# A two-layer decoder trunk on eight cores: first weight loads placed behind tokens, four banks for own keys and queries, part of the softmax sums on TensorE, and the last down projection ordered by token tile

## The edit

GpSimd issues the first key weights at once, the second and third after 20 and 28 token chunks, and the rest in the loop over units. The own units rotate through four PSUM banks instead of two. In attention, for key tiles 9, 11, 13, ... the sum of the probabilities is a matmul with ones into bank 5 and not an addition on VectorE (10 of 28 and 12 of 32 steps); the gating matmuls of the next head, which used bank 5, now take turns in the three score banks, and the halo sum moves to bank 6 and to a later step. The last down projection of layer 1 holds its 16 weight tiles in 16 buffers of their own and runs token tile by token tile; squares, sum, scale and store of the result follow by tile.

```diff
+RING = [("s", 0), ("s", 1)]
+for _c, (_h, _qi, _kt) in enumerate(STEPS):
+    if _c + 2 < NST:
+        RING.append(("s", _c + 2))
+    if _qi == 1 and _h < 7 and _kt in (12, 18, 24):
+        RING.append(({12: "gate", 18: "t0", 24: "t1"}[_kt], _h + 1))
+RPOS = {u: p for p, u in enumerate(RING)}
+def on_tensor(kt):
+    return kt >= 9 and kt % 2 == 1
...
         def own_unit(u, w, t, ready=None, squares=None):
-            b = u % 2
-            if u >= 2:
-                PE.wait_ge(*rp_v.at(u - 2))
+            b = u % 4
+            if u >= 4:
+                PE.wait_ge(*rp_v.at(u - 4))
...
+    def ring_bank(user):
+        return RPOS[user] % 3
+    def ring_free(user):
+        p = RPOS[user]
+        if p >= 3:
+            kind, x = RING[p - 3]
+            PE.wait_ge(*(ex_s.at(x) if kind == "s" else gs_v.at(x, "add") if kind == "gate" else bt_s.at(x, 0 if kind == "t0" else 1)))
...
         def scores(c):
-            b, hb2 = c % 3, h % 2
+            b, hb2 = ring_bank(("s", c)), h % 2
...
-            if c >= 3:
-                PE.wait_ge(*ex_s.at(c - 3))
+            ring_free(("s", c))
...
         def values(c):
...
+            if on_tensor(kt):
+                if kt == 9 and c > 28:
+                    PE.wait_ge(*dl_s.at(h - 1 + qi, 1 - qi))
+                ins = PE.matmul(PS[5][:, lo:512], onesb[:, :], PT[c % 4][:, lo:512], start=(kt == 9), stop=False, skip_group_check=True)
+            ins.then_inc(*pv_mm.up(c))
...
+        def sums_last(t):
+            t0, n = FT1[t]
+            PE.wait_ge(*sc_g.at("y", t, 15))
+            b = bank(lb_s.at("y", t))
+            KU["sum", "y", t] = b
+            PE.matmul(PS[b][:, 0:n], onesf[:, :], sacc[:, t0:t0 + n], start=True, stop=True).then_inc(*bu_mm.up("sum", "y", t))
+        def down_last():
+            g = NG - 1
+            for t, (t0, n) in enumerate(FT1):
+                for oc in range(16):
+                    if t == 0:
+                        PE.wait_ge(*(wl_ld[0].at("last") if oc < 10 else wl_ld[oc - 9].at()))
...
+                    unit(("down", 1, g, oc, t), None, t0, n, PER, lambda ch, c0, n: aT[:, ch, c0:c0 + n], range(PER), ready, WL[oc])
+                    if oc == 3 and t > 0:
+                        sums_last(t - 1)
+            sums_last(2)
...
+        def result(t, oc):                                   # VectorE
+            t0, n = FT1[t]
+            x = xT(oc)[:, t0:t0 + n]
+            V.wait_ge(*rb_s.at("y", t))
+            V.scalar_tensor_tensor(x, x, gall[:, 4, oc:oc + 1], rB[:, t0:t0 + n], ALU.mult, ALU.mult).then_inc(*yv.up(t, oc))
+        for t, (t0, n) in enumerate(FT1):
+            for oc in range(16):
+                residual(("down", 1, NG - 1, oc, t), oc, t0, n, bf_v.at("down", 1, NG - 2, oc, t))
+                if t > 0 and oc >= 8:
+                    result(t - 1, 2 * oc - 16)
+                    result(t - 1, 2 * oc - 15)
...
     def gpsimd_program():
-        for h in range(8):
+        def load_key(h):
             G.dma_start(out=Wk[h][:, :, :].rearrange("p a b -> p (a b)"), in_=wk_d[h]).then_inc(*wk_ld[h].up())
-        for h in range(8):
+        def load_query(h):
             G.dma_start(out=Wq[h][:, :, :].rearrange("p a b -> p (a b)"), in_=wq_d[h]).then_inc(*wq_ld[h].up())
...
+        load_key(0)
+        for h, n in ((1, 20), (2, 28)):
+            G.wait_ge(*xg_v.at(n))
+            load_key(h)
+        G.wait_ge(*cso_ld.at())
+        table(0)
+        load_key(3)
...
         for u in range(48):
+            if u in (1, 2):
+                table(u)
             rope_add(u)
+            if u < 4:
+                load_key(4 + u)
+            if 6 <= u < 22 and u % 2 == 0:
+                load_query((u - 6) // 2)
```

More of the change, by code:

```diff
@@ L35 @@
 SSCH = [(0, 1, 2), (3, 4, 5), (6, 7, 8), (9, 10, 11), (12, 13), (14, 15), (), ()]
+OWN_U = [(w_, h_, t_) for w_ in range(2) for h_ in range(8) for t_ in range(3)]
+OWN_K = [u for u, (w_, h_, t_) in enumerate(OWN_U) if w_ == 0 and t_ < 2]
 class Signal:
@@ L243, in build_program @@
     saccE = a.take("saccE", [128, 128], F32); e16 = a.take("e16", [128, 16], F32)
+    WL = []
+    for lo, n in ((QT_pos - R0, 6), (58752, 2), (171008, 2), (65536, 6)):
+        a = span(lo)
+        WL += [a.take(f"wl{len(WL) + i}", [128, PER, 128], BF16) for i in range(n)]
     def xT(oc):
@@ L293, in build_program @@
     xe_g, se_g, zr_s, zr_v, z_s, z_v, h1_g, e16_v = (sig("xe_g"), sig("se_g"), sig("zr_s"), sig("zr_v"), sig("z_s"), sig("z_v"), sig("h1_g"), sig("e16_v"))
+    wl_ld = [sig(f"wl_ld{i}", 16) for i in range(7)]
     yv, ys, yg = sig("yv"), sig("ys"), sig("yg")
@@ L311, in build_program @@
                     W.append((wgu_d[(layer * 44 + g * PER + fi) * 2 + gu], 2048))
-            for oc in range(NCH):
+            for oc in range(NCH if layer == 0 or g < NG - 1 else 0):
                 WD[layer, g, oc] = len(W)
@@ L319, in kfi_unit @@
     def kfi_unit(k):
-        return (k // 2) * 3 + k % 2 if k < 16 else 48 + k - 16
+        return OWN_K[k] if k < 16 else 48 + k - 16
     def tensor_program():
@@ L359, in tensor_program @@
         PE.wait_ge(*c_v.at("ones"))
[L360 to L372, removed]
-        for h in range(8):
-            PE.wait_ge(*wq_ld[h].at())
-            for t in range(3):
-                own_unit(24 + h * 3 + t, Wq[h], t)
+        for u, (which, h, t) in enumerate(OWN_U):
+            ready, squares = None, None
+            if u == 0:
+                ready, squares = (lambda ch: xg_v.at(ch)), (0, 6)
+            if u == 1:
+                ready, squares = (lambda ch: xg_v.at(16 + ch)), (16, 7)
+            if u == 2:
+                PE.wait_ge(*xc_v.at())
+                PE.wait_ge(*sq_s.at("C"))
+                for ch in range(NCH):
+                    ins = PE.matmul(PS[5][:, 0:36], onesb[:, :], sqc[:, ch, :], start=(ch == 0), stop=(ch == 15))
+                ins.then_inc(*ss_mm.up("C"))
+            PE.wait_ge(*(wq_ld if which else wk_ld)[h].at())
+            own_unit(u, (Wq if which else Wk)[h], t, ready, squares)
         PE.wait_ge(*ln_s.at(0))
@@ L544, in values @@
                 PE.wait_ge(*pe_s.at(c - 1))
-            PE.matmul(PS[3][:, lo:512], VV[h % 2][:, kt, :], PT[c % 4][:, lo:512], start=(kt == 0), stop=(kt == nkt - 1)).then_inc(*pv_mm.up(c))
+            ins = PE.matmul(PS[3][:, lo:512], VV[h % 2][:, kt, :], PT[c % 4][:, lo:512], start=(kt == 0), stop=(kt == nkt - 1))
+            if on_tensor(kt):
[3 more added lines that the diff above has]
+            ins.then_inc(*pv_mm.up(c))
             if qi == 1 and kt < 24:
@@ L553, in denominator @@
         def denominator(h, qi):
[L554 to L563, removed]
+            PE.wait_ge(*ac_v.at(SIDX[h, qi, 26 + 4 * qi]))
+            PE.matmul(PS[5][:, :], onesf[:, :], acc[qi][:, :], start=False, stop=True, skip_group_check=True).then_inc(*dn_mm.up(h, qi))
         PE.wait_ge(*rp_v.at(95))
@@ L584, in attention @@
             if qi == 1:
-                if kt == 8:
+                if kt == 25:
                     PE.wait_ge(*hd_v.at(h))
-                    PE.wait_ge(*dl_s.at(h, 0))
-                    PE.matmul(PS[5][:, 0:17], onesf[:, :], acch[:, :], start=True, stop=True).then_inc(*hn_mm.up(h))
+                    PE.matmul(PS[6][:, 440:457], onesf[:, :], acch[:, :], start=True, stop=True).then_inc(*hn_mm.up(h))
                 if h < 7:
                     if kt == 12:
-                        PE.wait_ge(*hr_v.at(h))
-                        gates(h + 1, 5)
+                        ring_free(("gate", h + 1))
+                        gates(h + 1, ring_bank(("gate", h + 1)))
                     if kt == 18:
-                        choose(h + 1, 5)
+                        ring_free(("t0", h + 1))
+                        choose(h + 1, ring_bank(("t0", h + 1)))
                     if kt == 24:
-                        choose_halo(h + 1, 5)
+                        ring_free(("t1", h + 1))
+                        choose_halo(h + 1, ring_bank(("t1", h + 1)))
             sample_tensor(c)
@@ L651, in back @@
         ring = {"k": 0}
-        bank_free[0:8] = [ex_s.at(NST - 3), ex_s.at(NST - 2), ex_s.at(NST - 1), pe_s.at(NST - 1), ce_v.at(71), dl_s.at(7, 1),
+        bank_free[0:8] = [ex_s.at(NST - 1), ex_s.at(NST - 1), ex_s.at(NST - 1), pe_s.at(NST - 1), ce_v.at(71), dl_s.at(7, 1),
                           ha_v.at(7), dat_s.at()]
@@ L660, in bank, with unit @@
             return b
-        def unit(key, i, t0, n, nch, rhs, order=range(16), ready=None):
+        def unit(key, i, t0, n, nch, rhs, order=range(16), ready=None, wl=None):
+            wt = WB[i % 4] if wl is None else wl
             KU[key] = ring["k"]
@@ L667, in unit @@
                     PE.wait_ge(*ready(ch))
-                ins = PE.matmul(PS[b][:, 0:n], WB[i % 4][:, ch, :], rhs(ch, t0, n), start=(j == 0), stop=(j == nch - 1))
+                ins = PE.matmul(PS[b][:, 0:n], wt[:, ch, :], rhs(ch, t0, n), start=(j == 0), stop=(j == nch - 1))
```

(151 more changed lines are left out.)

## What the kernel has to compute

```python
D_MODEL, D_FF, SEQ, DEPTH = 2048, 5632, 4096, 2        # 8 heads of 128, MoBA blocks of 256 keys, top 3
for layer in range(DEPTH):
    h = rmsnorm(x, norm_mix[layer])
    if layer == 0:
        # q, k, v, gates and conv input = h @ w_in ; rope(q), rope(k)
        # attention over the 3 best past blocks and the own block, and a gated convolution of 3 taps
        mix = concat([moba_attention(q, k, v), gate_b * conv(gate_c * x_conv)]) @ w_o
    else:
        mix = pooled(h) @ w_pool * pool_scale
    x = x + mix
    h = rmsnorm(x, norm_ffn[layer])
    x = x + (silu(h @ w_gate) * (h @ w_up)) @ w_down
y = x * rsqrt(mean(x * x) + eps) * norm_final
```

## Baseline

| what | value |
|---|---|
| time, median of 3 runs (lowest to highest) | 3702.7 us (3699.25 to 3703.53) |
| the profiled execution: its time, its span on the slowest core | 3699.4 us, 3698.4 us |
| TensorE busy, VectorE busy, ScalarE busy, GpSimd busy | 90%, 45%, 23%, 35% of the span |
| 0 to 40 us: TensorE busy, DMA share | 0.59 us, 0.98 |
| 40 to 100 us: TensorE busy, DMA share | 23.10 us, 0.86 |
| 0 to 110 us: share of the 16 DMA engines held by the weight loads of GpSimd's queue (8.39 MB), by SyncE's queue (11.91 MB) | 46.9%, 36.3% |
| last wait for a token chunk on the chain of waits ends at | 99.1 us |
| next run of matmuls on that chain starts at | 109.75 us |
| 48 matmuls of three units (32 of 512 columns, 16 of 36) | 7.47 us or 9.16 us |
| 1000 to 1560 us (attention): TensorE, VectorE busy, granted clock | 455.8 us, 435.7 us, 0.92 |
| addition of 512 probabilities a partition on VectorE (L1206) | 801 ns each, 464 of them |
| from 3648.7 us on: 16 stores of the result, 514 KB each | 8.4 MB in about 37 us |
| final scaling on VectorE, 1,028 columns (L1395) | 2954 ns (5 of them), 1626 ns (6) |

### Profiler output for the unedited kernel

One profiled execution on the slowest core, in us unless ns is written; L12 is line 12 of the kernel. 1 busy time (PEld: TensorE's weight loads), 2 busy tenths in 40 slices (PEclk: granted clock), 3 DMA queues, 4 the chain that ended last, 5 costly groups with the idle time before them and its releaser, 6 DMA issues.

```text
span 3698.4 us, 60959 instructions; the slowest of 8 cores (3689.3 to 3698.4 us)
## 1 busy us (share of the span) xinstructions
PE 3322.1 (90%) x20778; PEld 1959.6 (53%) x20778; DVE 1676.3 (45%) x2888; ACT 837.3 (23%) x1551; POOL 1289.1 (35%) x1317
## 2 busy tenths in 40 slices
PE   2789999987778878899999999999979999999995
PEld 0334344433344434466666666666556666666663
DVE  1446688786887877622232222322342322223224
ACT  1203444313334434432101000011441010010112
POOL 1221788884841221333212212123442122121234
PEclk9899999998889989999999999999989999999997
DMA  9324655546532432564454444444334544545445
GB/s 187 133 48 141 199 195 190 187 149 166 144 97 69 97 81 52 93 140 75 75 78 74 70 81 73 77 74 67 57 55 72 81 75 71 84 72 79 74 70 119
DMA packets 164675, 371.71 MB, mean 101 GB/s; under 512 B 50172, under 2 KB 67712, under 8 KB 162712
## 3 DMA queue, kind: packets, MB, share of 16 engines
q0 software_dynamic: 78176, 260.11, 36.3%
q1 hardware_dynamic: 83168, 105.97, 9.6%
q10 hardware_dynamic: 3032, 1.73, 0.2%
HBM read 509.92 MB, written 38.22 MB: 148 GB/s over the span
## 4 chain that ended last, share of the span: by engine, by line
PE 76%; DVE 9%; issue 7%; POOL 3%; DMA 2%; ACT 2%; ACTq 1%; DVEq 0%; SPq 0%; POOLq 0%
PE ps L668 53%; PE ps L336 3%; PE ps L423 3%; PE ps L500 3%; PE ps L425 3%; PE ps L436 2%; DVE acc L1206 2%; PE ps L395 2%; PE ps L529 1%; PE ps L530 1%; PE ps L545 1%; DMA xst<-x_ab 1%; DVE bmax L1057 1%; ACTq L785 1%; DVE t L1045 1%
## 5 line engine op out<-in xcount | busy, mean ns | idle before, releaser
L668 PE MATMUL ps<-xgB,wb 128*128 128x348 bf16 (+2 forms) x8448 | 1242.3, 309 | 9.1 <-ACT xgB L962 8.5
L668 PEld LDWEIGHTS ps<-xgB,wb 128*128 128x128 bf16 x8448 | 821.2, 97 | 428.8 <-issue 10.6
L668 PE MATMUL ps<-aT,wb 128*128 128x348 bf16 (+2 forms) x4224 | 619.7, 309 | 0.0
L668 PEld LDWEIGHTS ps<-aT,wb 128*128 128x128 bf16 x4224 | 409.8, 97 | 208.6
L989 ACT ACTIVATE fsg<-ft 128x348 f32<-128x348 f32 (+2 forms) x264 | 129.6, 492 | 1539.2 <-DVE ft L1343 1537.5
L1576 POOL TENSOR_TENSOR fsr<-fsg,rB 128x348 f32<-128x348 f32 (+2 forms) x264 | 240.9, 913 | 633.7 <-ACT fsg L989 371.4
L500 PE MATMUL ps<-xgA,wb 128*128 128x352 bf16 (+1 forms) x1152 | 321.8, 324 | 123.3 <-DVE YC L1171 67.6
L1206 DVE TENSOR_TENSOR acc<-acc,PT 128x512 f32<-128x512 f32 (+3 forms) x464 | 371.8, 801 | 100.2 <-ACT PT L930 77.1
L1057 DVE TENSOR_REDUCE bmax<-ps 128x2 f32<-128x512 f32 (+1 forms) x528 | 347.6, 674 | 131.1 <-PE ps L436 81.3
L1343 DVE TENSOR_TENSOR ft<-ps,rB 128x348 f32<-128x348 f32 (+2 forms) x264 | 136.6, 518 | 497.9 <-PE ps L668 470.3
L930 ACT ACTIVATE PT<-ps 128x512 bf16<-128x512 f32 x480 | 273.4, 576 | 369.9 <-PE ps L530 253.8
(11 more groups left out here) (278 smaller groups left out, 3467.0 us busy)
## 6 DMA issues: line engine op xcount, KB each, us to landing
wb<-wgu POOLq DMA_DIRECT2D x176, 512.0 KB, 5.6
wb<-wd POOLq DMA_DIRECT2D x128, 352.0 KB, 4.5
xst<-x_past SPq DMA_DIRECT2D x96, 256.0 KB, 5.0
wb<-wc POOLq DMA_DIRECT2D x24, 512.0 KB, 6.4
xst<-x_ab SPq DMA_DIRECT2D x32, 256.0 KB, 5.1
v_scr<-vb SPq DMA_DIRECT2D x64, 128.0 KB
KT<-kt_scr SPq DMA_DIRECT2D x8, 1024.0 KB, 7.4
VV<-v_scr SPq DMA_DIRECT2D x8, 1024.0 KB, 14.1
```

The costliest lines, as they stand in the source:

```text
L668: ins = PE.matmul(PS[b][:, 0:n], WB[i % 4][:, ch, :], rhs(ch, t0, n), start=(j == 0), stop=(j == nch - 1))
```

## A guess before measuring

Three places bound differently: DMA engines at the start, VectorE emptying the convolution's bank in attention, norm and stores at the end. Savings of 71 + 20 + 27 = 118 us gave 3585 us, range 3545 to 3630.

## On the chip

Change in run time: -2.9%.

| | before | changed |
|---|---|---|
| ratio of the times, with its 95% interval | 1 | 0.9709 (0.9687 to 0.973) |
| time that follows from it | 3701.0 us (median) | about 3593 us |
| lowest time measured | 3698.0 us | 3586.8 us |
| mean span of cores 0 to 3 in the profiled execution | 3693.9 us | 3579.6 us |

The kernel became 2.9% faster; the forecast was 3585 us in a range of 3545 to 3630. In three of the six executions of the changed kernel (4008.5 to 4045.4 us) one die or both ran at a lower granted clock; the ratio and the lowest time come from the other three (3586.8, 3594.3 and 3597.9 us), and since the profiled one is among the slow ones, all rows of the changed kernel come from cores 0 to 3, whose die kept a clock of 0.973 against 0.862 on the other.

A forecast was written before the change was run, and what follows sets the result against it.

The forecast's parts named there:

- Start: Up to the own keys and queries: later weight loads save 35 us, four banks 8 and 28 us, together 71 us.
- the token stream: Start: all but three of 16 weight loads move behind the tokens; about 42 us leaves the front, counted as 35 us.
- the banks: Start: four banks let matmuls start after the last chunk, 8 us, and take most rotation waits, 28 us.
- the earlier restart: Start: the next matmuls, which started only at 109.75 us, can start after the last token chunk: 8 us.
- the waits for the rotation on VectorE: Start: four banks take most of the 33.6 us in which a bank waited for VectorE's rotation: 28 us.
- Attention: Attention stage: bank waits 50 us and clock 10 us gained, against 37 us of new matmuls and some stalls: net 20 us.
- the 50 forecast: Attention: TensorE's 100.7 us of waits for VectorE to empty the convolution's bank halve, saving 50 us.
- 37 us of new matmuls: Attention: 176 added matmuls of 512 columns at 0.21 us each cost TensorE 37 us.
- 10 us back from the clock: Attention: TensorE's granted clock of 0.92 rises a little, giving 10 us.
- gates in the score banks: Attention: gates in the score ring cost some stalls, within the net of 20 us; no size of their own.
- End: After the last down matmul: about 50 us of norm and stores falls to 23 us by tile, saving 27 us.
- The way to slower: Token stream bound by four buffers, bank gain swallowed, attention adding 37 us and more, 27 us saved at end: 3715 us; slower 0.02.

## Afterwards

### Why the prediction was right, and what it had wrong inside

The kernel became faster by 108 us (3701 to about 3593 us, ratio 0.9709) because of three separate things: the stage of own keys and queries ends 61.7 us earlier, attention is 22.3 us shorter, and what follows the last down matmul is 29.0 us shorter. Each of the parts was also put alone into the kernel before. Its stage gained 27.1 us with only the weight loads moved behind the tokens, 48.5 us with only the four banks, 22.3 us with only the attention part, 29.3 us with only the tile-ordered end. They add up to 127.2 us; the whole gave 113.6 us of span. The difference lies in the start, where moved weights and banks give 61.7 us together and 75.6 us apart.

- **Start, forecast 71 us, measured 61.7.** This was the step that failed, in both of its terms. The forecast gave 35 us to the token stream and 36 us to the banks (8 for the earlier restart, 28 for the waits for the rotation on VectorE).
  - *The token stream.* It did end 34 us earlier (64.1 us instead of 98.4 on the same core), as forecast. But beside four banks it was worth only 13.1 us (first value matmul at 216.7 us with the banks alone, 203.6 us with both). The step failed in taking the weight loads out of the front without asking where they go: they went to where the own keys are stored. There a key store took 6.7 us to land in the median, up to 22.8 us on the chain, instead of 2.1 us in the kernel with four banks alone, and GpSimd, which sums the keys into two buffers, waited 37.6 us for stores instead of 6.7 (means of four cores). VectorE in turn waited 41.0 us for GpSimd and TensorE 20.2 us for VectorE, even with four banks. With the 4,240 KB token copy moved behind the key stores and the rest of the change kept, the start was only 6.8 us shorter and GpSimd still waited 33.9 us, so it is mostly the weight loads and not the copy. That the same 16 DMA engines serve both queues is also what the Trainium skill says (DMA: Bandwidth & Descriptors, "Issuing engines are not separate DMA queues"): transfers issued by SyncE and GpSimd run on the same engines and interleave. The landing times of 2.1 and 6.7 us agree.
  - *The banks.* Alone they gave 48.5 us, not 36, because the forecast counted the gaps and left out the clock. Before, the last 624 matmuls of the stage took 131.3 us: 24.3 us of gaps, 12 of 2.03 us, and 107.0 us of matmuls at a mean granted clock of 0.92. With four banks they took 95.2 us, without a gap and at 1.00. So the gaps gave 24.3 us and the clock 11.9 us. The other 12.3 us lie before these matmuls, in the earlier restart and the first rotation waits. Gaps and restart together are 36.6 us, as forecast; the clock is the term that was left out.
  - The two errors had opposite signs, so the sum was only 9 us off. That is luck.
- **Attention, forecast 20 us, measured 22.3.** The mechanism was right: VectorE's additions held the bank of the convolution. With every sum left on VectorE and the rest of that part kept, attention took 715.8 us, as before (715.4), and with the moved sums 693.1 us. The sizes were off on both sides. The waits for that bank fell by 36.7 us (127.0 to 90.3), less than the 50 forecast, which was half of the 100.7 us of a stretch of 560 us, while the whole stage had 127.0. All idle time fell by 39.7 us. On the other side TensorE's busy time rose by only 18.5 us, where 37 us of new matmuls and 10 us back from the clock make 27; the mean granted clock rose from 0.92 to 0.95. The net of 20 us came out because the two misses cancel. The cost that was forecast for gates in the score banks did not show.
- **End, forecast 27 us, measured 29.0.** It left 20.4 us where 23 were forecast. The parts were split otherwise than forecast: on core 0 the last stores ended only 4.5 us after the scaling, where 12 us were counted for a third of the stores, and the norm and scaling of the last tile took 14.9 us, where 10 us were counted. The scaling itself took 8.7 us, about a third of the 23.8 us before.
- **The way to slower** (a token stream bound by its four buffers, bank gains swallowed, new matmuls without shorter waits) did not happen in any of its parts.

### What to carry to other kernels

A load taken out of a full stretch of the DMA engines lands in another one: before counting its time as gained, look at which stores or loads there have a waiter and how many buffers stand between. Where TensorE has a short gap in every unit, another bank can give back more than the gaps: here the clock gave 11.9 us on top of 24.3, so read the pace of the same matmuls at both clocks. And when two measures work on the same stage, run each alone: here they gave 27 and 49 us, and 62 together. A sum that comes out right, as here, does not show that its terms were.

### What the runs showed of the hardware

- With 12 gaps of 2.03 us in 131.3 us of the stage of own keys and queries, the granted clock (as a share of 2.4 GHz) was 0.92 in the mean; the same 624 matmuls without gaps ran at 1.00. In the changed kernel, with stalls of up to 6.7 us between 66 and 155 us, it was 0.90.
- A scaling of 1,028 columns on VectorE, which reads two tensors from SBUF, took 3.37 us while GpSimd multiplied other parts of the same tensors, and 1.28 us once GpSimd was done: on core 0 GpSimd's last piece ended at 3672.4 us, VectorE's piece from 3670.1 to 3673.5 us took 3.37 us, and the next five, of the same size and in the same tensor, 1.28 us each. (The 2954 and 1626 ns in the table of the kernel before are means over both kinds.) The Trainium skill (SBUF — State Buffer, "Who interferes with whom") says that a VectorE instruction with two SBUF inputs contends with a GpSimd instruction that reads SBUF. These durations agree with it; no run here took GpSimd's part away.
- Stores of 172 KB in place of 514 KB, three times as many, landed in 2.1 to 2.8 us in the median, where the large ones took 4.9 and 11.5 us. The kernel ended 4.5 us after the last scaling (3580.5 and 3585.0 us), where it was 16.3 us before.
